# Gathering an expert's tokens straight into transposed form, and moving the gate from the scatter matrix to the expert's output

### What is the reference?

```python
logits = (xf @ w_router + b_router)
top_v, top_i = lax.top_k(logits, TOP_K)
gates = jax.nn.softmax(top_v, axis=-1)
...
def expert_block(args):
    xb, eid = args                       # the rows of the tokens that chose expert eid
    gu = xb @ w_gate_up[eid] + b_gate_up[eid]
    gate = jnp.minimum(gu[:, :D_FF], SWIGLU_LIMIT)
    up = jnp.clip(gu[:, D_FF:], -SWIGLU_LIMIT, SWIGLU_LIMIT)
    glu = gate * jax.nn.sigmoid(gate * SWIGLU_ALPHA)
    return ((up + 1.0) * glu) @ w_down[eid] + b_down[eid]
...
y = zeros.at[row_tok].add(out * row_gate[:, None])
```

### Which lines change?

The gather is turned round: the tokens `h2` become the stationary operand, a tile of 128 tokens x 128 features at a time, and the 0/1 matrix the moving one with 64 columns. Its results are the eight tiles of `x_t` as they are needed, and one copy on ScalarE keeps them. The turning and the first copy are gone. The gather goes in two halves, one where the gather was and one where the turning was. The second 0/1 matrix is gone too: `p_t` is now the transpose of `p_row` (widened to 128 columns, the slots twice), and two products with one column give each slot's gate, by which ScalarE scales `z` as it copies it out. ScalarE's copy of the gathered tokens for the next item comes after that of `z`.

```diff
-        x_row = sb("x_row", [P, HALF])
-        p_row = sb("p_row", [P, TT, SLOTS])
-        p_gate = sb("p_gate", [P, TT, P])
+        p_row = sb("p_row", [P, TT, P])
+        gate_c = sb("gate_c", [P, TT])
...
+        gate_s = sb("gate_s", [P, 1])
...
                 act_e.wait_ge(s_xg, it + 1)
-                act_e.copy(x_row[:, :], bank[3][:, :]).then_inc(s_xr, 1)
-
-            def keep_turned(it):
-
-                act_e.wait_ge(s_xT, it + 1)
-                act_e.copy(x_t[:, :, :].rearrange("p (a f) s -> p a f s", a=2),
-                           bank[3][:, :].rearrange("p (f a s) -> p a f s", f=4, a=2)).then_inc(s_xt, 1)
+                act_e.copy(x_t[:, :, :], bank[3][:, :].rearrange("p (k s) -> p k s", k=KT)).then_inc(s_xt, 1)
...
                 act_e.wait_ge(s_pt, it + 1)
-                act_e.copy(p_t[:, :], bank[3][:, 0:T]).then_inc(s_ptk, 1)
+                act_e.copy(p_t[:, :], bank[3][:, 0:T])
+                act_e.copy(gate_s[:, :], bank[3][:, T:T + 1]).then_inc(s_ptk, 1)
...
+                act_e.wait_ge(s_ptk, it + 1)
+                act_e.wait_ge(s_dn, it + 1)
+                act_e.activation(z[:, :], bank[0][:, :], ACT.Copy, scale=gate_s[:, 0:1]).then_inc(s_z, 1)
                 if not last:
                     keep_gathered(it + 1)
-                act_e.wait_ge(s_dn, it + 1)
-                act_e.copy(z[:, :], bank[0][:, :]).then_inc(s_z, 1)
-                if not last:
-                    keep_turned(it + 1)
...
-                s1 = slot1[:, :, :].rearrange("p b s -> p (b s)")
                 for t in range(TT):
-                    dve.tensor_scalar(p_row[:, t, :], s1[:, ds(boff, SLOTS)], rank1[:, t, ds(e, 1)], None, ALU.is_equal)
-                for t in range(TT):
-                    ins = dve.tensor_scalar(p_gate[:, t, :], s1[:, ds(boff, P)], rank1[:, t, ds(e, 1)],
-                                            gates[:, t, ds(e, 1)], ALU.is_equal, ALU.mult)
-                ins.then_inc(s_p, 1)
+                    dve.tensor_scalar(p_row[:, t, :], slot1[:, :, :].rearrange("p b s -> p (b s)")[:, ds(boff, P)],
+                                      rank1[:, t, ds(e, 1)], None, ALU.is_equal)
+                dve.tensor_copy(gate_c[:, :], gates[:, :, ds(e, 1)].rearrange("p t e -> p (t e)")).then_inc(s_p, 1)
...
-            def gather():
-
-                for t in range(TT):
-                    for a in range(2):
-                        ins = mm(bank[3][a * SLOTS:(a + 1) * SLOTS, :], p_row[:, t, :], h2[:, t, a * HALF:(a + 1) * HALF],
-                                 start=t == 0, stop=t == TT - 1)
-                ins.then_inc(s_xg, 1)
-
-            def turn_gathered(it):
-
-                pe.wait_ge(s_xr, it + 1)
-                for f in range(4):
-                    ins = nc.tensor.transpose(bank[3][:, f * P:(f + 1) * P], x_row[:, f * P:(f + 1) * P], ident[:, :])
-                ins.then_inc(s_xT, 1)
+            def gather(tiles=range(KT)):
+
+                for k in tiles:
+                    for t in range(TT):
+                        ins = mm(bank[3][:, k * SLOTS:(k + 1) * SLOTS], h2[:, t, k * P:(k + 1) * P],
+                                 p_row[:, t, 0:SLOTS], start=t == 0, stop=t == TT - 1)
+                if k == KT - 1:
+                    ins.then_inc(s_xg, 1)
 
             pe.wait_ge(s_h2, 2)
             pe.wait_ge(s_p, 1)
-            gather()
+            gather(range(KT // 2))
...
             ins.then_inc(s_mixed, 1)
-            turn_gathered(0)
+            gather(range(KT // 2, KT))
...
                 for t in range(TT):
-                    ins = nc.tensor.transpose(bank[3][:, t * P:(t + 1) * P], p_gate[:, t, :], ident[:, :])
+                    nc.tensor.transpose(bank[3][:, t * P:(t + 1) * P], p_row[:, t, :], ident[:, :])
+                for t in range(TT):
+                    ins = mm(bank[3][:, T:T + 1], p_row[:, t, :], gate_c[:, t:t + 1],
+                             start=t == 0, stop=t == TT - 1)
                 ins.then_inc(s_pt, 1)
...
-                    gather()
+                    gather(range(KT // 2))
                 pe.wait_ge(s_av, it * 2 + 2)
                 down(5, range(4))
                 if not last:
-                    turn_gathered(it + 1)
+                    gather(range(KT // 2, KT))
```

More of the change, by code:

```diff
@@ L264, in build @@
         s_xg = sem("x_gathered")
-        s_xr = sem("x_row_ready")
-        s_xT = sem("x_turned")
         s_xt = sem("x_t_ready")
@@ L544, in evacuate @@
                 sigmoid(1)
+                act_e.wait_ge(s_ptk, it + 1)
+                act_e.wait_ge(s_dn, it + 1)
+                act_e.activation(z[:, :], bank[0][:, :], ACT.Copy, scale=gate_s[:, 0:1]).then_inc(s_z, 1)
                 if not last:
                     keep_gathered(it + 1)
-                act_e.wait_ge(s_dn, it + 1)
-                act_e.copy(z[:, :], bank[0][:, :]).then_inc(s_z, 1)
-                if not last:
-                    keep_turned(it + 1)
             keep_gathered(0)
-            keep_turned(0)
             act_e.wait_ge(s_items, 2)
```

### Where does the old version spend its time?

One profiled execution on the slowest core, in us unless ns is written; L12 is line 12 of the kernel. 1 busy time (PEld: TensorE's weight loads), 2 busy tenths in 40 slices (PEclk: granted clock), 3 DMA queues, 4 the chain that ended last, 5 costly groups with the idle time before them and its releaser, 6 DMA issues.

```text
span 1099.9 us, 12562 instructions
## 1 busy us (share of the span) xinstructions
PE 1021.7 (93%) x4660; PEld 393.9 (36%) x4660; DVE 222.4 (20%) x621; ACT 163.9 (15%) x316; POOL 9.6 (1%) x25
## 2 busy tenths in 40 slices
PE   6999989999999999999999999999999999999995
PEld 5588553333333323333333333333332333233331
DVE  1253141111111111111111111111111111111113
ACT  2211021111111111111111111111111111111112
POOL 2000000000000000000000000000000000000000
PEclk9999979999999999999999999999999999999998
DMA  9823338999999999999999999999999999999994
GB/s 375 320 86 144 105 153 343 430 428 429 429 429 429 429 428 428 428 427 429 428 428 428 428 427 429 429 429 428 428 429 429 429 429 428 428 428 427 429 428 170
DMA packets 31337, 423.77 MB, mean 385 GB/s; under 512 B 4623, under 2 KB 4798, under 8 KB 5694
## 3 DMA queue, kind: packets, MB, share of 16 engines
q1 hardware_dynamic: 29454, 421.57, 90.8%
q10 hardware_dynamic: 1872, 2.05, 0.7%
HBM read 422.56 MB, written 1.05 MB: 385 GB/s over the span
## 4 chain that ended last, share of the span: by engine, by line
DMA 59%; PE 38%; DVE 1%; issue 1%; ACT 1%; SPq 0%; ACTq 0%; PEldq 0%; DVEq 0%
DMA ring<-in_w_down 58%; PE bank L1129 13%; PE bank L1116 8%; PE bank L916 6%; PE bank L1005 3%; PE bank L1145 2%; PE bank L912 1%; PE bank L1070 1%; PE bank L1178 1%; DMA x_sb<-in_x 0%; PE bank L1024 0%; PE bank L904 0%; PE bank L1078 0%; DVE y_out L875 0%; PE bank L977 0%
## 5 line engine op out<-in xcount | busy, mean ns | idle before, releaser
L1116 PE MATMUL bank<-ring,x_t 128*64 128x512 f32 x2048 | 466.4, 598 | 13.5 <-DMA ring<-in_w_gate_up 12.5
L1129 PE MATMUL bank<-ring,act 128*64 128x512 f32 x1024 | 239.0, 598 | 32.3 <-DMA ring<-in_w_down 32.3
L1116 PEld LDWEIGHTS bank<-ring,x_t 128*64 128x64 f32 x2048 | 134.0, 136 | 295.7 <-issue 244.1
L1129 PEld LDWEIGHTS bank<-ring,act 128*64 128x64 f32 x1024 | 68.5, 136 | 173.8 <-issue 117.7
L824 DVE TENSOR_TENSOR gu_b<-bank,bias_e 128x512 f32<-128x512 f32 x64 | 44.2, 691 | 350.8 <-PE bank L1145 350.8
L768 DVE TENSOR_SCALAR p_row<-slot,rank 128x64 f32 (+1 forms) x64 | 13.3, 252 | 394.4 <-issue 394.3
L533 ACT COPY gu_sb<-bank 128x512 f32<-128x512 f32 x64 | 37.4, 585 | 244.0 <-PE bank L1116 244.0
L916 PE MATMUL bank<-h_t,ring 128*128 128x256 f32 x320 | 70.3, 380 | 1.3 <-ACT h_t L425 1.3
L1178 PE MATMUL bank<-z,p_t 64*128 64x512 f32 x256 | 63.6, 615 | 0.7 <-ACT z L549 0.7
L916 PEld LDWEIGHTS bank<-h_t,ring 128*128 128x128 f32 x320 | 60.4, 190 | 10.0 <-ACT h_t L425 1.5
L1070 PE MATMUL bank<-h,p_row 128*64 128x512 f32 x256 | 62.2, 607 | 0.0
(11 more groups left out here) (184 smaller groups left out, 334.5 us busy)
## 6 DMA issues: line engine op xcount, KB each, us to landing
ring<-in_w_gate_up SPq DMA_DIRECT2D x128, 2048.0 KB, 24.0
ring<-in_w_down SPq DMA_DIRECT2D x64, 2048.0 KB, 24.4
ring<-in_w_in SPq DMA_DIRECT2D x6, 2048.0 KB, 20.2
ring<-in_w_out SPq DMA_DIRECT2D x2, 2048.0 KB, 11.7
x_sb<-in_x SPq DMA_DIRECT2D x2, 512.0 KB, 4.1
out<-y_out SPq DMA_DIRECT2D x2, 512.0 KB, 2.7
gffn_bc<-in_norm_ffn_g ACTq DMA_DIRECT2D x1, 512.0 KB, 11.0
g_bc<-in_norm_final_g ACTq DMA_DIRECT2D x1, 512.0 KB, 26.3
```

The costliest lines, as they stand in the source:

```text
L1116: ins = mm(bank[h][a * SLOTS:(a + 1) * SLOTS, :], x_t[:, k, :], w[:, kk, a, :], start=k == 0, stop=k == KT - 1)
L1129: ins = mm(bank[0][a * SLOTS:(a + 1) * SLOTS, :], act[:, k, :], w[:, kk, a, :], start=k == 0, stop=k == KT - 1)
```

### What were the times without the change?

| | before |
|---|---|
| time, median of 3 runs | 1104.08 us (1101.66 to 1104.17) |
| the profiled execution's own time | 1101.66 us |
| its span | 1099.9 us |
| TensorE (PE) busy | 1021.7 us, 93% |
| TensorE weight loads (PEld) busy | 393.9 us, 36% |
| VectorE (DVE) busy | 222.4 us, 20% |
| ScalarE (ACT) busy | 163.9 us, 15% |
| read from HBM | 422.56 MB, 385 GB/s over the span |
| the chain of waits that ended last | DMA 59%, PE 38% |

### What happened to the run time?

Change in run time: +1.1%.

The changed kernel takes 1116.3 us (median of 4 runs, 1114.11 to 1116.39), the kernel before 1103.33 us in the same comparison (1101.66 to 1104.17). The ratio is 1.0114, with a 95% interval of 1.0096 to 1.0133: slower by about 13 us.

The account below looks back on a forecast made before the run. Weight transfers were taken to bound the expert loop, so TensorE's +1.53 us per item would fit under 29.36 us and cost nothing. With about 1 us more in the prologue, the forecast was 1105 us, within 1101.5 to 1114 us.

Parts of the forecast that it names:

- What bounds the loop: Expert loop: weight transfers set the pace, 29.36 us per item at 429 GB/s, with TensorE busy for 27.46 us.
- The limit for an item: Expert loop: TensorE has some 2.2 us to spare per item; an item under 29.36 us keeps the loop's period.
- The size of the new item: Expert loop, TensorE: products added less work removed give +1.53 us, or 28.7 us per item.
- What a product costs: New gather on TensorE: weight loads set the pace, so 64 columns cost as 32 do; 32 records, 3.74 us.
- The prologue: Ahead of the loop: the new gather with its second half costs about 1 us more in all.
- The step by which a delay there passes straight to the end: Ahead of the loop: the ring is full, so a delay, put at about 1 us, passes straight to the end.
- The other engines: ScalarE and VectorE: they lose short instructions that nothing waits for; no size given.
- The way to the other side: Expert loop: slow 64-column products add 2.9 us, item 30.0 us, TensorE the limit, about 1126 us; chance of slower 0.27.

### Why was the prediction wrong?

It foresaw 1105 us, practically no change, within 1101.5 to 1114 us; the changed kernel took 1116.3 us against 1103.3 us. The main cause of the loss is TensorE's item in the expert loop. It grew from 27.13 to 29.21 us, beyond the 28.90 us per item that the kernel before needed on average, so that TensorE instead of the weight transfers now sets the pace. With the first item's gather put back, and so only the loop changed, the kernel still lost 6.5 us. The second cause is the prologue, the work ahead of the loop: the kernel before with nothing but the first item's gather in the new form lost 4.5 us. Either alone gave a time within the stated range (1110.28 and 1108.19 us); together they left it.

- **What bounds the loop.** It named the weight transfers, and that held for the kernel before. The traces show 428 to 431 GB/s in the windows of items after the first, and in the kernel before with only the first item's gather in the new form the chain of waits was still DMA for 58%. The Trainium skill, "DMA: Bandwidth & Descriptors", section "Where 436 GB/s comes from", puts the ceiling of the 16 ports at 435 GB/s; no item's window read from the kernel before and the changed one shows more than 431 GB/s. The same section names about 358 GB/s as what binds transfers from HBM, which these are; the 428 to 431 GB/s lie above that, and the measurement decides.
- **The limit for an item: the step that failed.** It compared the new item with the steady period of 29.36 us and took what lies below it as free, some 2.2 us per item. An item of 29.21 us is below it and yet cost 7.9 us by the two traces (31 items took 9.7 us longer, the last one 1.8 us less). The ring holds the weights of a whole item when the loop starts, so 32 items need the transfers of 31 only within the loop, and the kernel before did its first items in 27.13 us and the first 31 in 28.90 us on average (from 164.91 to 1060.76 us). That average is the limit, and it leaves 1.8 us. The runs bracket it: with the gate put back as well as the first item's gather, the item was 28.87 us and the time 1104.51 us, no different from before; with the first item's gather put back alone, each item had the 0.34 us of the new gate as well, it was 29.21 us, and the time 1110.28 us.
- **The size of the new item: short by 0.5 us.** It added 1.53 us, for 28.7 us; measured were 2.08 us, for 29.21 us. The price of the new products came out near: 3.83 us for both halves against 3.74 us. That was partly luck: it took the router's 16 records at their busy time, 1.87 us, which counts overlaps; from start to start they held TensorE for 1.70 us, so a record with 64 columns costs a little more than one with 32. What was taken off for the old ones was too much. Adding the busy times 1.89 and 0.63 us counts overlaps twice; from start to start the old gather and its turning held TensorE for 1.72 and 0.56 us. The 0.16 us of idle time didn't go either, since after the change the trace shows it again, ahead of the gather's second half. The gate's two products lengthened the item by 0.34 us instead of 0.47 us. Of the 0.2 us that remain, most lies in the groups ahead of the two halves, which held TensorE for 1.86 and 3.82 us instead of 1.76 and 3.76 us. With its own 28.7 us the loop would have lost nothing by the right limit; with 29.21 us and the limit of 29.36 us, neither. Either miss alone was enough to hide it.
- **What a product costs.** It took the pace for that of the weight loads, and the trace fits that, as the number of columns hardly matters at the granted clock of 1.00: a record of the new gather with 64 columns takes 0.12 us (1.93 us for 16), one with 32 columns in the router 0.11 us (1.70 us for 16), one with a single column in the gate 0.11 us (0.44 us for four, start to start). The Trainium skill, "TensorE: Matmul & The Clock Gate", section "LDWEIGHTS (loading the stationary operand)", gives a load's time in ns as its columns divided by 1.2; for 128 columns that is an estimate of 107 ns, and these rows lie at or a little above it. At the granted clock of 0.50 a record of the new gather took about twice that, 0.21 us (3.28 us for 16).
- **The prologue: 5 us instead of 1 us.** It counted the new gather ahead of the loop as about 1 us more. Up to the first item it was 2.6 us more: at the granted clock of 0.50 the two halves held TensorE for 3.28 and 3.44 us, where the old gather took 3.61 us at that clock, and its turning 0.53 us after the clock had risen. Then came what the prediction had no term for: in the profiled executions the clock rose at about 174 us instead of 162 us, and the first sixteen records of the first item took 6.15 us instead of 3.65 us. The step by which a delay there passes straight to the end held: in the kernel before with only the first item's gather in the new form (1108.19 us), the loop's transfers began 5.3 us later in the trace, and TensorE's spare time gave none of it back.
- **The other engines.** ScalarE and VectorE were said to lose only instructions that nothing waits for. That held: TensorE's waits in an item of the changed kernel sum to 0.16 us, and that one is for its own products. The longer copy of `z` (687 ns instead of 586 ns) lies under the gather's second half.
- **The way to the other side.** It named TensorE becoming the limit as the strongest way to slower, for slow products at 1126 us, with something between near 1110 us. The mechanism was the one that came, but at the products' normal pace and below the period that it took for the limit. The slower router group from which it took the price of slow products ran while the granted clock fell (0.69 in the kernel before from 148 to 150 us), so the clock is in that price, and not only the product.

### What carries over to other kernels?

When a loop runs on transfers from a buffer that is full at its start, the spare time of the computing engine is to be read from the mean item over the whole loop, not from the steady period; compare the sum of all items with the time in which the transfers can end. Take what an instruction group holds an engine for from the starts of the group and of the next one, since busy times overlap, and don't count a short wait as saved unless its cause goes. To put a product's small side on the moving side trades columns streamed for stationary loads: here it replaced eight records and four transposes in 2.28 us by 32 records in 3.83 us, and the transposes that it saved were the cheaper part.

### What did the runs show of the hardware?

How long TensorE's clock stayed low behind the new gather was not expected. In the changed kernel the granted clock is 0.50, 1.2 GHz, in every window from 152 to 174 us; from 160 to 168 us the engine's records fill the windows, with the two halves of the gather, four records of 512 columns between them, and a few small products at the end. It rose at about 174 us, within the first item's products with 512 columns, which began at 168.99 us. In the kernel before with only the first item's gather in the new form it rose between 174 and 176 us, those products having begun at 169.39 us. With the old gather it rose ahead of the loop: at about 162 us, with the gather from 157.92 us on, in the kernel before; between 164 and 166 us, with the gather from 159.40 us on, where the first item's gather alone was put back; and at about 160 us, with the gather from 157.66 us on, where the gate was put back too. Why it rose when it did was not tried.

It did not stay low as long in every execution, and the time went with it. Of the five executions of the changed kernel four had a mean granted clock of 0.985 and took 1116.14 to 1116.39 us; one had 0.990 and took 1114.11 us. With only the first item's gather in the new form, six of ten had 0.985 or 0.986 (1107.28 to 1110.02 us) and four 0.988 or 0.989 (1105.01 to 1107.42 us), while all 21 of the kernel before had 0.991. So a part of the prologue's loss seems to come in some executions and not in others; where in them the clock rose was not recorded.
